# Conditioning products 1 and 2 of a streaming encoder layer, streamed in 1 MB pieces beside other GEMMs, with a reordered retention and prologue

**Profiler page.** The page is one execution under the profiler, slowest core; times in us unless marked ns, Lnnn a source line. Parts: engine busy times, 40 slices in busy tenths (PEclk is TensorE's granted clock), DMA queues, the critical chain, the costliest instruction groups (busy, mean ns, idle before and its releaser), DMA issues. The chain is left out here.

```text
span 757.1 us, 8763 instructions
## 1 busy us (share of the span) xinstructions
PE 625.8 (83%) x3468; PEld 380.6 (50%) x3468; DVE 306.9 (41%) x434; ACT 191.0 (25%) x385; POOL 107.6 (14%) x135
## 2 busy tenths in 40 slices
PE   1588999999997669999999967289999988688920
PEld 0255788888754248888886845233333322222300
DVE  5599596324435277443965526400000000000017
ACT  5468523333241010012003035021212211111111
POOL 6851000010012112000000010111111111100013
PEclk9879999999999889999999998579999999989975
DMA  9923021253598868432330369738999999999843
GB/s 372 426 88 125 3 93 33 109 197 142 214 414 300 374 236 299 158 151 111 112 112 0 139 264 413 287 123 335 426 426 441 416 427 427 418 434 430 341 153 123
DMA packets 21832, 190.99 MB, mean 252 GB/s; under 512 B 5408, under 2 KB 5920, under 8 KB 13216
## 3 DMA queue, kind: packets, MB, share of 16 engines
q1 hardware_dynamic: 12048, 167.50, 54.3%
q0 software_dynamic: 8160, 18.89, 6.7%
q10 hardware_dynamic: 1584, 4.04, 1.3%
HBM read 184.49 MB, written 16.40 MB: 265 GB/s over the span
## 5 line engine op out<-in xcount | busy, mean ns | idle before, releaser
L488 PE MATMUL bank<-parts,parts 128*128 128x512 f32 x1080 | 256.1, 398 | 3.6 <-DVE working L1424 2.9
L488 PEld LDWEIGHTS bank<-parts,parts 128*128 128x128 f32 x1080 | 203.2, 189 | 53.7 <-issue 4.9
L765 PE MATMUL bank<-weights,working 128*64 128x512 f32 x352 | 88.7, 663 | 16.6 <-DMA weights<-in_p_up 15.3
L765 PEld LDWEIGHTS bank<-weights,working 128*64 128x64 f32 x352 | 27.1, 152 | 71.0 <-issue 54.5
L1596 DVE TENSOR_TENSOR working<-working,bank 128x256 f32<-128x256 f32 x16 | 6.7, 421 | 136.1 <-ACT working L1126 135.1
L461 PE MATMUL bank<-weights,working 128*32 128x512 f32 x192 | 28.3, 728 | 26.6 <-DMA weights<-in_p_ada 25.7
L1334 DVE TENSOR_TENSOR parts<-weights,parts 128x4096 fp32r<-128x4096 f32 x6 | 26.6, 4425 | 50.7 <-ACT parts L981 50.7
L765 PE MATMUL bank<-working 128*64 128x512 f32 x160 | 37.1, 619 | 5.1 <-DMA working<-in_p_up 5.1
L793 PE MATMUL bank<-weights,working 128*64 128x512 f32 x176 | 40.2, 599 | 1.1 <-ACT working L1139 1.1
L1320 DVE TENSOR_TENSOR parts<-weights,parts 128x4096 fp32r<-128x4096 f32 x9 | 39.8, 4425 | 0.3
L450 PE MATMUL bank<-working 128*128 128x128 f32 (+2 forms) x160 | 23.1, 300 | 17.6 <-DVE working L1513 7.3
(11 more groups left out here) (274 smaller groups left out, 697.0 us busy)
## 6 DMA issues: line engine op xcount, KB each, us to landing
weights<-in_p_up SPq DMA_DIRECT2D x11, 4096.0 KB, 25.8
weights<-in_p_ada SPq DMA_DIRECT2D x12, 2048.0 KB, 12.4
weights<-in_p_in SPq DMA_DIRECT2D x11, 2048.0 KB, 7.9
weights<-in_p_down SPq DMA_DIRECT2D x11, 2048.0 KB, 28.3
working<-in_p_up SPq DMA_DIRECT2D x4, 4096.0 KB, 35.3
working<-in_p_down SPq DMA_DIRECT2D x10, 1024.0 KB, 32.9
weights<-in_p_ret SPq DMA_DIRECT2D x2, 2048.0 KB, 8.3
weights<-in_p_out SPq DMA_DIRECT2D x2, 2048.0 KB, 7.6
```

Of the source, the lines that this page charges most:

```text
L488: ins = mm(o[:, :], x[:, k, 128 * t:128 * t + 128], w[:, k, lo:lo + 512], start=k == 0 and n == 0, stop=k == kt - 1 and n == 2)
L765: ins = mm(ps[2 + u][64 * e:64 * e + 64, :], xgT[:, u, k, 64 * e:64 * e + 64], ups[slot][:, e, 512 * k:512 * k + 512], start=k == 0, stop= ...
```

**Timings so far.**

| | before |
|---|---|
| Runs | 758.96, 756.56 and 760.6 us, median 758.96 |
| Profiled execution | 758.93 us |
| Its span | 757.1 us, so 1.8 us lie around it |
| PE busy | 625.8 us (83%) |
| DVE, ACT, POOL busy | 306.9, 191.0 and 107.6 us |
| Mean DMA | 252 GB/s, 190.99 MB in packets |

**Reference program.**

```python
mod = silu(c) @ w_ada + b_ada
sh1, sc1, gt1, sh2, sc2, gt2 = split(mod, 6)
n = rmsnorm(x, norm1) * (1 + sc1) + sh1
u, q, k, v, g, gate_a, gate_b = split(n @ w_in)
y_a = s5_mixer(u, ...) @ w_s5_out
y_b = (retention(q, k, v, s0) * silu(g)) @ w_ret_out
merged = sigmoid(gate_a) * y_a + sigmoid(gate_b) * y_b
x = x + gt1 * (merged @ w_out)
n2 = rmsnorm(x, norm2) * (1 + sc2) + sh2
x = x + gt2 * hmoe(n2)
```

**Patch.** It moves work, and computes the same:

- Products 1 and 2 no longer come as four 2 MB panels each. `ada_half(m, k)` takes one of eight 1 MB pieces from one of two slots (`ada1_at`, `ada2_at`), and accumulates in bank 5 or 6. Pieces of product 1 follow projection GEMMs 11 to 17 (two after the 17th); pieces of product 2 follow gate GEMMs.
- The q and k transposes stand after projection GEMMs 15 and 16. The rotation runs on DVE ahead of `lesser_parts(5)`, and its scratch lies where g is written, so ACT's first Silu (`j == 12`) waits for `rope_done`.
- `adaT(1)` stands before head 0. Panel in7's three GEMMs stand after heads 0, 1 and 2. ACT makes the high halves of in7, in8 and in9; `highT` becomes `high1`, and the copy `high_moved` is gone.
- The places of panels in7 to out1 change, with the S5 gate weights in one slot of product 1 (`glu_load`) and a sixth place.
- Prologue: transposes are packed four to a bank, as two channel blocks of the prompt or four of the streams; DVE modulates four blocks at a time; `u_chunks` runs two output blocks side by side; `within_chunks(0)` stands before `chunk_inputs(0)`; parts of the S5 tables (`b_by_lag`, the compacted C) move earlier, and the load of C goes ahead of panel in0. The same packing holds for `x2T`.
- POOL loads `x2` after product 2 is done, and the S5 states earlier.

Cut to its core:

```diff
-        place = ([0, 1, 2, 3] + [0] + [1, 4, 1, 4, 1, 4] + [1] + [3, 0, 4, 1] + [3, 0, 4, 1] + [2, 1, 4, 2, 1, 4, 2, 1, 4])
+        place = ([0, 1, 2, 3] + [0] + [1, 4, 1, 4, 1, 4] + [1, 4, 5, 1] + [4, 5, 4, 1, 5])
...
+            def ada_half(m, k):
+
+                if k == 0:
+                    turn(("ada", m), 4 + m)
+                o = ps[4 + m]
+                if m == 1:
+                    at_, ready = ada1_at[ada1_place(k)], f"ada1_in{ada1_place(k)}"
+                else:
+                    at_, ready = ada2_at[k % 2], f"ada2_in{k % 2}"
+                pe.wait_ge(S[ready], 16 * (k // 2 + 1))
+                for c in range(4):
+                    ins = mm(o[32 * c:32 * c + 32, :], condT[:, k, :], at(at_ + 512 * c, 512), start=k == 0, stop=k == KD - 1)
...
+            for g in range(2):
+                prompt_transposes("xT", x_in, g, 1 + g)
+            ada_part(3)
+            for g in range(2):
+                stream_transposes("xT", x_in, g, 4 + g)
+            for g in range(2, 4):
+                prompt_transposes("xT", x_in, g, (3, 7)[g - 2])
+            adaT(0, 6)
...
+            u_chunks(0, (0, 6))
             b_transposes(0, 3)
-            u_chunk(2)
-            b_transposes(3, 6)
-            u_chunk(3)
-            b_transposes(6, 8)
+            u_chunks(2, (4, 7))
+            b_transposes(3, 8)
+            within_chunks(0)
             chunk_inputs(0)
-            for a in range(4):
+            for a in range(1, 4):
                 within_chunks(a)
...
+                if 10 <= j <= 16:
+                    ada_half(1, j - 10)
+                if j == 16:
+                    ada_half(1, 7)
+                if j == 14:
+                    pe.wait_ge(S["rope_done"], 2)
+                    by_head(0, "qT")
+                if j == 15:
+                    pe.wait_ge(S["rope_done"], 4)
+                    by_head(1, "kT")
...
-            scores(0)
-            ada(1)
-            head(0)
             adaT(1)
-            head(1)
-            ada(2)
-            head(2)
-            adaT(2)
-            head(3)
-
-            pe.wait_ge(S["high_moved"], 1)
-            for p in range(7, 11):
-                for t in range(T):
-                    split_gemm(("in", p, t), ("in", p), t, highT, nTlow, KD)
+            for h in range(HEADS):
+                head(h)
+                if h < T:
+                    split_gemm(("in", 7, h), ("in", 7), h, high1, nTlow, KD)
+
+            for n, (p, t) in enumerate([(p, t) for p in range(8, 11) for t in range(T)]):
+                split_gemm(("in", p, t), ("in", p), t, high1, nTlow, KD)
+                if n >= 2:
+                    ada_half(2, n - 2)
+            ada_half(2, 7)
...
+            def ada1_load(k):
+                if k < 2:
+                    multiplied(sp, ("y", 3))
+                else:
+                    sp.wait_ge(S["ada_read"], 3 + k - 1)
+                n = ada1_place(k)
+                sp.dma_start(at(ada1_at[n], 2048), half_panel(1, k)).then_inc(S[f"ada1_in{n}"], 16)
...
+            def ada2_load(k):
+                if k < 2:
+                    sp.wait_ge(S["og_ready"], T * HEADS)
+                    for r, n in enumerate((3, 3, 2)):
+                        sp.wait_ge(S[f"s0_out{r}"], 16 * n)
+                    sp.wait_ge(S["kv_out"], 16 * HEADS)
+                else:
+                    sp.wait_ge(S["ada_read"], 3 + KD - 1 + k - 1)
...
+                if key in (("in", 5), ("in", 6)):
+                    for k in ((0, 1), (2, 3, 4, 5))[key[1] - 5]:
+                        ada1_load(k)
+                if key == ("in", 7):
+                    ada1_load(6)
+                    ada1_load(7)
+                    glu_load()
...
-            act.wait_ge(S["hf_out"], 16)
-            run(cp(highT, high1), "high_moved")
...
+                for g in range(2):
+                    ks = slice(4 * g, 4 * g + 4)
+                    o = multiplied(dve, (name, "S", g)).rearrange("p (k b f) -> p k b f", k=4, f=FRAMES)
+                    smp = nT[:, ks, SEQ:NTOK].rearrange("p k (b f) -> p k b f", f=FRAMES)
+                    run(tt(smp, o, bc(scsh[:, sc, ks, 1:NCOND], 3, FRAMES), MUL))
+                    run(tt(smp, smp, bc(scsh[:, sh, ks, 1:NCOND], 3, FRAMES), ADD), frees=(name, "S", g))
...
+            mod_rows(1)
             keys_and_scores(0)
-            mod_rows(1)
-            retention(0)
-            retention(1)
-            mod_rows(2)
-            retention(2)
-            split_panel(0)
-            retention(3)
-            split_panel(1)
-            scales(3, V_N2, 2)
+            lesser_parts(6)
+            for c in range(4):
+                copied(dve, ("glu", c))
+                run(tt(oT[:, c, :], uT[:, c, :], zT[:, c, :], MUL), "oT_ready")
+            for h in range(HEADS):
+                retention(h)
+                if h == 1:
+                    lesser_parts(7)
+            lesser_parts(8)
```

More of the change, by code:

```diff
@@ L567, in y_sum, with u_chunks @@
                 filled(ins, ("y", a))
-            def u_chunk(c):
-                chan_gemm(("u", c), ("in", 0), c, nT, KD, "xT" if c == 0 else None)
+            def u_chunks(c, banks):
+                wv = panel(("in", 0), KD, 512)
+                o = [turn(("u", c + n), bank) for n, bank in enumerate(banks)]
+                for k in range(KD):
+                    if c == 0:
+                        modulated("xT", k)
+                    for n in range(2):
+                        ins = mm(o[n][:, 0:NTOK], wv[:, k, 128 * (c + n):128 * (c + n) + 128], nT[:, k, :],
+                                 start=k == 0, stop=k == KD - 1)
+                        if k == KD - 1:
+                            filled(ins, ("u", c + n))
+                last_turn["in", 0] = ("u", c + 1)
             def b_transposes(first, last):
@@ L697, in _ @@
             pe.wait_ge(S["xn2_ready"], T)
-            for k in range(KD):
-                transposes(("x2T", k), [(128 * t, 128, 128, gg[:, t, 128 * k:128 * k + 128]) for t in range(T)])
+            for g in range(4):
+                prompt_transposes("x2T", gg, g)
+                if g % 2:
+                    stream_transposes("x2T", gg, g // 2, 4 + g // 2)
             pe.wait_ge(S["wr_in"], 16)
@@ L1381, in _ @@
             states(3)
-            for n in range(3, 6):
-                lesser_parts(n)
-            multiplied(dve, ("y", 3))
+            lesser_parts(3)
+            lesser_parts(4)
             dve.wait_ge(S["ret_in"], 16)
@@ L1399, in _ @@
                 run(tt(x2_, tmp[2], tmp[3], ADD), "rope_done")
-            for c in range(4):
-                copied(dve, ("glu", c))
-                run(tt(oT[:, c, :], uT[:, c, :], zT[:, c, :], MUL), "oT_ready")
+            lesser_parts(5)
             def keys_and_scores(h):
@@ L1465, in _ @@
             split(oT, oThigh, oTlow, "oT_split")
-            for n in range(2, 5):
+            for n in range(3, 5):
                 split_panel(n)
@@ L1689, in _ @@
             pool.wait_ge(S["skips_ready"], 16)
+            for g in range(2):
+                copied(pool, ("xT", "S", g))
             for q in range(4):
```

255 lines of the change are left out of this document (137 added, 118 removed).

**Forecast.** Experts are bound by weight loads and start when earlier stages end; in the retention no engine is full. From 758.93, -7.1 + 15.8 - 9.9 - 6.0 - 9.8 + 0.65 - 2.5 = -18.9 gave 740.0 us, range 728 to 752.

**Outcome.** New time over old: 0.975, so faster.

The changed kernel takes 739.06 us (735.74, 743.2, 738.53, 739.58), the kernel before 758.49 beside it: a ratio of 0.975, 95% interval 0.971 to 0.978. In the experiments' first set the same two gave 735.43 and 758.98, 0.971 (0.968 to 0.975). The forecast was 740.0.

The account below looks back on a forecast made before the run.

Parts of the forecast that it names:

- B: The 18 projection GEMMs: pieces of product 1, transposes and a 5.5 us cost at piece 2 add 15.8 us.
- D: The heads, 57.0 us before: 51.0 with in7's GEMMs between them, so -6.0 us, bounds 45 and 73.
- A: Start to the first projection GEMM, 87.22 us before: -7.1 us, bounds -3.9 and -9.
- C: From the projection GEMMs to head 0, 22.1 us before: 12.2 left, so -9.9 us.
- E: The gate GEMMs, 68.7 us before: nine GEMMs and the pieces of product 2 take 58.6, so -9.8 us.
- F: The end, `x2T` to the gathered rows: an earlier first down-projection load gives -2.5 us, taken between 0 and 5.
- Rival 2: States late in the heads, as panels load beside state writes: 5.3 us a head, 10.6 in all, 750.6 us; chance 0.12.
- Rival 1: No new waits: piece 2 in time, clock held in the heads, expert start gains 5 us: 730 us; chance 0.15.
- Rival 3: Slower: 12 refills of pieces, a loss if each lands after 13.8 us; at 16 us, 799 us; chance 0.04.

Follow-up runs that it names:

- e3: Only the prologue of the change, with the packed `x2T`, on the kernel before: 749.13 us, ratio 0.987.
- e1: On the changed kernel, piece 2 of product 1 issued ahead of panel in6 instead of behind it: 730.26 us, ratio 0.963.
- e2: On the changed kernel, panel in7's three GEMMs moved behind head 3 instead of after heads 0, 1 and 2: 753.55 us.
- e8: On e5, the first down-projection load of the experts waits for the last out GEMM: 729.87 us against 725.04 of e5.
- e9: On e5, the last part of pair 2's up-projection load waits until the first rows are gathered: 726.54 us, ratio 0.959.
- e7: On the changed kernel, the eight pieces of product 2 in a row after the last gate GEMM: 759.41 us, ratio 0.999.
- e4: On the changed kernel, the first down-projection load of the experts waits for the last out GEMM, as before the change: 741.58 us.
- e5: On e1, DVE's low half of panel in8 made as two halves, in heads 1 and 2: 725.73 us, ratio 0.956; repeated, 725.04.

**Why the prediction was right, and where not.**

The mechanism was right in the main: each of the steps it named moved in its direction, and the total came within a microsecond of the first measurement (739.06 against 740.0; it is 4.6 above the 735.43 of the experiments' first set). That it came so near is in part luck. B cost 3.7 us more than predicted and D gained 5.2 more, so they nearly cancel, and the profiled execution, from which the table is made, stands 3.3 us under its median.

**A, right in size, with one reason wrong and one term missing** (-8.3, predicted -7.1). The 3.65 us wait for ACT went down to 0.47, as priced; the GEMM started 3.3 earlier instead of 3.9. Its remaining 3.81 us wait is for the streams' modulation. The prediction holds the scales back by eight more transposes; six were added (24 ahead of product 0's instead of 18), and they are not the last thing that the scales wait for. DVE is busy until 36.57 with a step of the S5 tables (`b_by_lag`), which now stands ahead of the scales, and these end at 37.16 instead of 36.7:

```profile
33.47 3.10 DVE L1381 TENSOR_TENSOR weights<-weights 64x1024 f32<-64x1024 f32 x2
36.60 0.56 DVE L1367 SCALAR_TENSOR_TENSOR working<-working 128x72 f32<-128x72 f32 x1
```

Not counted was the lower clock behind the old wait for ACT. From there to the first projection GEMM it took 15.1 us before (72.15 to 87.22, at a granted clock of 0.77 up to 79.5) and takes 13.4 now (65.54 to 78.91, at 1.00): 1.7 us more. e3 shows that this gain stands by itself.

**B, right in kind, too small.** The wait came where it was forecast, at piece 2 and nowhere else. It was 5.58 and not 3.9, the lower clock cost 2.2 (0.9 on the piece, 1.3 on the GEMM) and not 1.6, and a GEMM beside pieces takes 5.78 a step instead of 5.61, which makes most of the last 1.4. The step that failed is the landing of "10.4 us" for in6 and piece 2: issued at 161.95 and 162.32, the piece is there at 174.27, 12.3 us after in6's issue. I had added one panel and one megabyte at 427 GB/s. The megabyte was right: piece 2 lands 2.5 us behind in6 (174.22 and 171.75). But in6 took 9.8 us from issue to landing and not 7.9, while in5 and in7 took 7.5 in the same execution. Not counted were the states that POOL now loads earlier. SP's queue, and then POOL's, in the changed kernel:

```profile
161.95 0.33 SPq L916 DMA_DIRECT2D weights<-in_p_in  x1
162.32 0.47 SPq L888 DMA_DIRECT2D weights<-in_p_ada  x1
```
```profile
156.30 1.06 POOL L1796 DMA_DIRECT2D working<-in_s  x2 [0.30 <-POOL working L1798]
157.35 0.53 POOL L1796 DMA_DIRECT2D weights<-in_s  x1
```

Three states and the masks go out 5 to 8 us ahead of in6, pieces 0 and 1 before them. The last state lands at 164.67, 2.7 us after in6 is issued, and from 165 to 175 the DMAs are nearly full:

```profile
165.00:170.00 5.00, 3.69 (x16) 2.63 (x14) 4.21 (x5) 0.56 (x1) 0.00 (x0) 1.00 0.97 354
170.00:175.00 5.00, 0.73 (x4) 0.20 (x8) 0.00 (x0) 4.50 (x3) 0.00 (x0) 0.72 0.90 380
```

Of the states only the list of changes says that POOL loads them earlier; the sum has no term for it. No run takes them away, so that they are what slowed in6 is argued from these times. By the fit that it cited from the Trainium skill ("DMA: Bandwidth & Descriptors", Anatomy of one DMA) the wait would have been 2.7 us, an estimate; the measured 5.58 decides. That fit is for one DMA, and here two queues had work at once. e1 shows that the wait is the queue's: with the piece ahead of in6 it is gone.

**C, right** (-10.5, predicted -9.9).

**D, the largest miss** (-11.2, predicted -6.0). The pace was right: heads 12.58, 12.60 and 15.68 us long, against 12.7 three times and 2.7 for head 2 (its wait is 3.06). Two terms were too large. "Head 3 ... 8.2 to the next GEMM, with 1 us of wait for states in it" took 4.99: only PE's own matmuls. The GEMM of in8 behind it waits for nothing, and no state is late (in e2, without GEMMs between the heads, PE waits 0.69 us for one). And "two lower-clock spells, 2" were none in this execution; they come and go (below). Together that is 3.2 + 2. (The bound of 45 is 46 by its own terms, 51.0 less three bank waits of 1 us and 2 of lower clock; 45.9 lies on it.) Rival 2 (states late) didn't come: POOL waits 0.84 and 1.30 us before its reloads in heads 0 and 1, where 9.31 stood before.

**E and F, right** (-9.2 and -2.6, predicted -9.8 and -2.5). F's cause is now shown, not only argued: 2 MB leave the stretch of the gather, which lands in 4.5 us instead of 8.2 (e8 and e9 move these bytes back and away). But its parts differ: the wait for the rows fell by 3.7, and `x2T` and router took 1.1 more (5.38 and 5.64 us at granted clocks of 0.50 and 0.95, after 4.54 and 5.35 at 0.60 and 1.00 before). The expert stage kept its length, as forecast.

**The rivals.** Rival 1 (no new waits, 730) has the time that e1 gives, 730.26, but by chance: e1 has only one of the three gains it named, and terms that this rival left alone came out otherwise. Rival 3 (slower, by refills that come late) is what e7 builds: 12 us between two refills is the cover, and without it the gain of the whole change is gone. (Its threshold of 13.8 us leaves out the 1.6 us of lower clock that it counts for each refill at 16 us; with these, and without the 5.5 counted twice, the loss would begin near 12.6.)

**What to carry to other kernels.**

When PE waits for other engines in a latency-bound stage, look for whole GEMMs whose inputs are ready: three of 5.7 us each fitted into the heads here and made them 1.5 us shorter, as they also kept the clock up. A streamed operand in two small slots costs no wait as long as a GEMM or two stand between uses (here 5.8 us each, and no wait for any piece of product 2), and is dear in a row (20 us); price its first late piece by everything queued ahead of it, on all queues, and try it ahead of the panel before it. Then cut a long DVE step into parts that fit the waits left over.

**What the runs showed that was not expected.**

The same wait of PE doesn't always cost the same. In the changed kernel and in e4, PE waits 3.06 us for DVE in head 2, and the work behind it is identical. These are the stretches of that head in the changed kernel, in e4 and in e5 (without the wait):

```profile
250.40:266.10 15.70, 11.65 (x76) 8.71 (x75) 11.23 (x17) 2.02 (x7) 3.62 (x6) 1.00 0.38 143
```
```profile
251.90:270.40 18.50, 14.42 (x76) 10.50 (x75) 11.27 (x17) 2.02 (x7) 3.72 (x7) 0.82 0.33 121
```
```profile
243.00:256.10 13.10, 11.65 (x76) 8.71 (x76) 9.14 (x17) 2.02 (x7) 3.62 (x6) 1.00 0.48 172
```

The granted clock is 1.00 in one and 0.82 in the other, and PE is busy for 11.65 or 14.42 us with the same matmuls. In six profiles with this wait the head took 15.7 (twice), 17.2, 17.4, 18.5 and 18.6. So the price of a 3 us wait is 3.1 to 6.0 us, and nothing in the order of the work tells which; why it differs stays open. The kernel without it is steadier too: 723.66 to 727.61 us in eleven runs, against 734.82 to 743.2 in ten of the changed kernel. But the wait is only a part of that: e1, which has it, spreads over 6.4 us in twelve runs, and e8, which hasn't, over 5.6 in six. Some 2 us more vary in the prologue, where PE waits 1.0 to 2.9 us for the last panel of product 0 and the first projection GEMM starts between 78.17 and 81.00.
